# Expert phase of a mixture-of-experts kernel: both inner halves of the second product from split halves, and four places for raw w1 and w3

## The chip, the cores and the metric

The kernel runs on one core of one Trainium2 chip, as one program. The metric is the device time of one execution in microseconds (us); lower is better. Before the change three runs took 2812.67, 2821.01 and 2825.45 us, median 2821.01.

## The reference

A two-layer backbone over 512 latent and 256 context tokens of width 1024. Each layer has an attention mixer and then a mixture of 64 experts with top-8 routing and one shared expert. In layer 0 the experts see 768 tokens, in layer 1 the 512 latent ones. The change touches only the routed experts. The reference sorts the (token, expert) pairs by expert, pads every expert's list to blocks of 128 rows, and computes block by block:

```python
def expert_block(args):
    tok, e = args                 # 128 token numbers of one block, and its expert
    xb = xpad[tok]                # 128 x 1024
    h = jax.nn.silu(xb @ w1[e]) * (xb @ w3[e])    # 128 x 256
    return h @ w2[e]              # 128 x 1024
yb = lax.map(expert_block, (slot_tok.reshape(n_blocks, EBLK), block_e))
routed = jnp.zeros((t + 1, d), xt.dtype).at[slot_tok].add(yb.reshape(n_slots, d) * slot_w[:, None])[:t]
```

All of it is float32. w1 and w3 are 1024 x 256, w2 is 256 x 1024: 1 MB each, 3 MB per expert.

## The kernel before

The expert phase (function `experts`, called once per layer) walks over blocks of 128 rows, expert by expert; the number of blocks is known only at run time, from a table that the router phase leaves in SBUF. Each entry of that table (`code`) holds the block's expert, the expert's order number o, the half of the split weights and the places of the raw ones, and the block's number within its expert; a number of 0 says that the block opens a new expert.

*Splitting.* A float32 matrix is split into a high part, rounded to TensorE's reduced float32 (fp32r), and a low part, the rest, again in fp32r. A product is then three fp32r products: high x high, high x low, low x high. ScalarE makes the high part with a cast, VectorE the low part with a subtraction. So the tiles are raw13 (raw w1, w3, in PARTS = 5 places of 8 KB per partition), w13h and w13l (two halves, one for the expert at work and one for the next), xh and xl (the rows of a block, transposed), raw2 (two halves of raw w2), w2h and w2l, gth and gtl.

*The second product before.* h is 128 x 256, so after the transposition (`turn_gate`) there are two inner halves k = 0 and 1 of 128. Half 0 goes by the split: gth, gtl, w2h, w2l. Half 1 is a plain float32 product from gt, a float32 copy, and raw2. `down` on TensorE issues first the two float32 matmuls of half 1 (512 columns each; the trace shows each as two records), then the index matmuls of a block four ahead (`between`), then waits for w2_lo and issues w2h, w2l and, after gt_lo, the low part of g.

*One step of each engine.* The order within an engine is written out by hand and the loops take two blocks per turn:
- TensorE, step b: `hidden(b)` (16 fp32r matmuls of high parts, with the transposes of the rows of block b+1 and `turn_gate(b-1)` between them, then 8 of the low part of x), then `down(b-1)`.
- ScalarE, step b: `rows_in(b+1)` (xh), `silu(b)`, `split13(b+2)` (four casts, only where block b+2 opens an expert), `rows_out(b-1)`, `next2` (the load of the next w2), `split2(b)` (w2h; waits until `down(b-1)` is through, as there is one w2h), `gate(b)` (gt, gth).
- VectorE, step b: `rows_in(b+1)` (xl), `product(b)`, `choose(b+5)`, `rest13(b+2)` (four subtractions, only for a new expert), `indices(b+4)`, `rest2(b)` (w2l), `gate(b)` (gtl).
- SP: the loads of w1 and w3 (`load13`), in order of the experts. A w1 waits until the w1 before has landed, and until the low parts that were made from its place are done: w13_lo counts four pieces per expert, and with five places w1 of expert o waits for 4(o-2), w3 for 4(o-2)+3.
- GpSimd gathers the rows of a block and scatters its results by indirect DMA.

Nothing else decides the order: each engine works down its list and waits at semaphores. The lines that matter in the trace are 1979 and 1985 (`hidden`), 2005 (float32 half), 1957 (index matmuls), 2012 and 2015 (split half), 2076 and 2181 (w13h, w13l), 2097 and 2200 (w2h, w2l), 2089 and 2090 (gt, gth), 2205 (gtl), 2194 (xl), 2187 (product).

Of the kernel before, what the change touches and what calls it, by code (L numbers as in the profile page):

```python
# [8 lines left out]
F32 = mybir.dt.float32  # L9
F32R = mybir.dt.float32r  # L10
# [3 lines left out]
ALU = mybir.AluOpType  # L14
# [3 lines left out]
P = 128  # L18
D = 1024
# [15 lines left out]
F = 256  # L35
KF = F // P
# [1769 lines left out]
def wait_for(eng, sem, value):  # L1806

    if not isinstance(value, int) or value > 0:
        eng.wait_ge(sem, value)


def experts(nc, s, a, l, n_t, r):
# [4 lines left out]
    PIECE = 4  # L1817
# [5 lines left out]
    with ExitStack() as ctx:  # L1823
        sb = lambda n, sh, dt=F32: ctx.enter_context(nc.sbuf_tensor(f"{n}_{l}", sh, dt))
# [9 lines left out]
        sidx = [sb(f"e_sidx{i}", [P, 1], U32) for i in range(2)]  # L1834
        tok = sb("e_tok", [P, 1])
        ge, g = sb("e_ge", [P, F]), sb("e_g", [P, F])
        gth, gtl = ([sb(f"e_gt{n}{i}", [P, P], F32R) for i in range(2)] for n in "hl")
        gt = [sb(f"e_gt{i}", [P, P]) for i in range(2)]
        w2h, w2l = (sb(f"e_w2{n}", [P, D], F32R) for n in "hl")
        ysb = [sb(f"e_y{i}", [P, D]) for i in range(2)]  # L1840
        psT, psY = ps("e_psT", 1024), ps("e_psY", 1024)
        psH = [ps(f"e_psH{i}", 512) for i in range(2)]
        psG, psI = ps("e_psG", 512), ps("e_psI", 512)
        gathered, stored = ([sem(f"{n}{i}") for i in range(2)] for n in ("gathered", "stored"))
        (w2_in, w13_hi, w13_lo, sel_ready, idx_mm, tok_ready, idx_ready, g_copied, s_copied, xg_clean, xt_mm, x_hi,
         x_lo, h_mm, e_ready, g_ready, gt_mm, gt_ready, gt_hi, gt_lo, y_mm, y_ready, pool_clear, sp_clear, act_clear, w2_hi, w2_lo) = (sem(n) for n in (
             "w2_in", "w13_hi", "w13_lo", "sel_ready", "idx_mm", "tok_ready", "idx_ready", "g_copied", "s_copied",
             "xg_clean", "xt_mm", "x_hi", "x_lo", "h_mm", "e_ready", "g_ready", "gt_mm", "gt_ready", "gt_hi", "gt_lo", "y_mm", "y_ready",
             "pool_clear", "sp_clear", "act_clear", "w2_hi", "w2_lo"))
        w13_in = [sem(f"w13_in{u}") for u in range(2)]  # L1850
        slots, slots_in = sb("slots", [P, P * (KMAX + 1)]), sem("slots_in")
# [24 lines left out]
        @block.sync  # L1876
        def _(sp):
            def load13(o):

                load = load_at(sp, o)  # L1880
                e = expert_of(load)
                for u, w in enumerate((w1, w3)):
                    wait_for(sp, w13_in[u], 16 * o)
                    sp.sem_inc(sp_clear, 1)
                    wait_for(sp, w13_lo, PIECE * (o - 2) + 3 * u)
                    sp.sem_inc(sp_clear, 1)
                    sp.dma_start(raw13[:, bass.DynSlice(part_of(load, u), 1), :, :].rearrange("p o k n -> p o (k n)"),
                                 w[bass.DynSlice(e, 1)].rearrange("e p n -> p e n")).then_inc(w13_in[u], 16)
# [61 lines left out]
        def _(pe):  # L1950
            def index(b, par, code):

                e = expert_in(code)
                pe.wait_ge(sel_ready, b + 1)
                wait_for(pe, idx_ready, b)
                for t in range(n_t):
                    mm = nc.tensor.matmul(psI[:, 0:6], sel[par][:, t, :], r.tab[:, t, bass.DynSlice(e, 1), :],
                                          start=(t == 0), stop=(t == n_t - 1))
                mm.then_inc(idx_mm, 1)
# [29 lines left out]
            def turn_gate(b):  # L1989

                pe.wait_ge(g_ready, b + 1)
                wait_for(pe, gt_lo, b)
                wait_for(pe, gt_ready, b)
                for k in range(KF):
                    tr = nc.tensor.transpose(psG[:, k * P:(k + 1) * P], g[:].rearrange("a (p k) -> a k p", k=KF)[:, k, :], s.ident[:])
                tr.then_inc(gt_mm, 1)

            def down(b, par, code, between):

                o, half = order_in(code), half_in(code)  # L2000
                pe.wait_ge(gt_ready, b + 1)
                wait_for(pe, y_ready, b)
                pe.wait_ge(w2_in, 16 * o + 16)
                for c in range(2):
                    nc.tensor.matmul(psY[:, c * 512:(c + 1) * 512], gt[par][:], raw2[:, bass.DynSlice(half, 1), 1, c * 512:(c + 1) * 512],  # L2005
                                     start=True, stop=False)
                between()
                pe.wait_ge(gt_hi, b + 1)
                pe.wait_ge(w2_lo, b + 1)
                for w in (w2h, w2l):  # L2010
                    for c in range(2):
                        nc.tensor.matmul(psY[:, c * 512:(c + 1) * 512], gth[par][:], w[:, c * 512:(c + 1) * 512], start=False, stop=False)
                pe.wait_ge(gt_lo, b + 1)
                for c in range(2):
                    mm = nc.tensor.matmul(psY[:, c * 512:(c + 1) * 512], gtl[par][:], w2h[:, c * 512:(c + 1) * 512], start=False, stop=True)  # L2015
                mm.then_inc(y_mm, 1)

            def step(b, m, par, before, code, later, first=False):

                def beside(k):  # L2020
                    turn(b + 1, m, 1 - par, k)
                    if k == 2 and not first:
                        turn_gate(b - 1)

                hidden(b, par, code, beside)
                if first:
                    index(b + 4, par, later)
                else:
                    down(b - 1, 1 - par, before, lambda: index(b + 4, par, later))

            n = pairs(pe)
            code = codes(pe, 0, 6)
# [1 line left out]
                index(b, b % 2, code[b])  # L2034
            for k in range(KD):
                turn(0, 0, 0, k)
            step(0, 0, 0, None, code[0], code[4], True)
            step(1, 1, 1, code[0], code[1], code[5])
            with pe.Fori(0, n - 1) as i:
                code = codes(pe, 2 * i + 1, 7)  # L2040
                step(2 * i + 2, i + 1, 0, code[0], code[1], code[5])
                step(2 * i + 3, i + 2, 1, code[1], code[2], code[6])
            m = ending(pe)
            code = codes(pe, m + 1, 2)
            hidden(m + 2, 0, code[1], lambda k: turn_gate(m + 1) if k == 2 else None)
            down(m + 1, 1, code[0], lambda: None)
            turn_gate(m + 2)
            down(m + 2, 0, code[1], lambda: None)

        @block.scalar  # L2050
        def _(act):
# [33 lines left out]
            def gate(b, par):  # L2085

                act.wait_ge(gt_mm, b + 1)
                wait_for(act, y_mm, b - 1)
                nc.scalar.copy(gt[par][:], psG[:, P:F]).then_inc(gt_ready, 1)  # L2089
                nc.scalar.copy(gth[par][:], psG[:, 0:P]).then_inc(gt_hi, 1)  # L2090

            def split2(b, code):

                act.wait_ge(w2_in, 16 * order_in(code) + 16)
                act.sem_inc(act_clear, 1)
                wait_for(act, y_mm, b)
# [55 lines left out]
        def _(dve):  # L2152
# [261 lines left out]
```

## Time and profile before

| | |
|---|---|
| median of three runs | 2821.01 us (2812.67 to 2825.45) |
| the profiled execution | 2813.77 us, its span 2812.0 us |
| TensorE busy | 2533.6 us, 90% of the span |
| VectorE busy | 1864.7 us, 66% |
| ScalarE busy | 1449.1 us, 52% |
| GpSimd busy | 664.7 us, 24% |
| mean granted TensorE clock | 0.953 |
| DMA | 649.09 MB, mean 231 GB/s |

The span has two expert phases: from about 602 us to 1405 us (layer 0) and from about 1996 us to 2735 us (layer 1). The shares above are averages over these and the attention phases, so a reader goes to stretches within an expert phase. The time of the profiled execution is the span and some 2 us around it. Matmuls are pipelined: their ends are modelled and neighbours overlap, so the cost of one is read from the distance between starts.

### The profile page before, as it was taken

How to read it: one execution, taken by the hardware profiler on the slowest of the kernel's cores; microseconds unless marked ns; L12 is line 12 of the kernel's file. 1: busy time of each engine (PE TensorE's matmuls, PEld its weight loads, DVE VectorE, ACT ScalarE, POOL GpSimd, SP SyncE). 2: the span in 40 equal slices, each digit the busy share in tenths (PEclk: the TensorE clock that was granted, in tenths of full speed). 3: DMA queues.
4: the chain of work that ended last, by engine and by line, in shares of the span. 5: the costliest groups of instructions: out<-in, count | busy, mean ns of one | idle time of the engine just before them, and what ended most of it. 6: DMA issues, size and time to landing. Idle time of an engine off the chain costs nothing. (4 is left out here: it accounts for less than half of the span.)

```text
span 2812.0 us, 53216 instructions
## 1 busy us (share of the span) xinstructions
PE 2533.6 (90%) x11425; PEld 1665.7 (59%) x11426; DVE 1864.7 (66%) x3394; ACT 1449.1 (52%) x2393; POOL 664.7 (24%) x662
## 2 busy tenths in 40 slices
PE   7997999869999999999949998989699999999980
PEld 2433545437777777777614445645377777777760
DVE  3325643638878877877748406934588888886856
ACT  3115642127767766766613205632377777776751
POOL 0000000113334333344300000000134444433423
PEclk9998999979999999999979999999899999999995
DMA  6773010149988988887776201011589989997857
GB/s 262 275 311 77 1 59 31 75 187 375 374 292 321 353 298 292 306 297 269 263 287 253 99 0 63 1 52 68 214 315 347 351 318 344 352 369 268 305 203 306
DMA packets 143850, 649.09 MB, mean 231 GB/s; under 512 B 34224, under 2 KB 41392, under 8 KB 85788
## 3 DMA queue, kind: packets, MB, share of 16 engines
q1 hardware_dynamic: 80700, 424.00, 40.3%
q10 hardware_dynamic: 19552, 137.45, 13.8%
q0 software_dynamic: 43520, 86.68, 8.2%
q8 instruction: 39, 0.64, 0.1%
q14 instruction: 39, 0.32, 0.0%
HBM read 628.00 MB, written 91.31 MB: 256 GB/s over the span
## 5 line engine op out<-in xcount | busy, mean ns | idle before, releaser
L2181 DVE TENSOR_TENSOR e_w13l<-e_raw,e_w13h x512 | 593.1, 1221 | 67.1 <-ACT e_w13h L2076 60.7
L1979 PE MATMUL e_psH<-e_w13h,e_xh 128*128 x1184 | 556.3, 470 | 11.6 <-issue 8.0
L2076 ACT CAST e_w13h<-e_raw x512 | 499.3, 1046 | 87.1 <-issue 64.0
L1979 PE MATMUL e_psH<-e_w13l,e_xh 128*128 x1184 | 470.9, 398 | 0.0
L1966 PE MATMUL e_psT<-ident,e_xg 128*128 128x128 f32 x1184 | 321.6, 274 | 11.4 <-DMA e_xg<-h_rows,e_gidx 10.3
L1985 PE MATMUL e_psH<-e_w13h,e_xl 128*128 x1184 | 307.8, 402 | 0.0
L2005 PE MATMUL e_psY<-e_raw,e_gt 128*128 x592 | 280.6, 597 | 8.5 <-ACT e_gt L2089 8.1
L1921 POOL DMA_INDIRECT y_rows<-e_y,e_sidx x148 | 250.4, 1692 | 136.1 <-POOL e_sidx L1918 126.9
L1918 POOL COPY e_sidx<-e_rows 128x1 uint32 (+1 forms) x148 | 125.5, 848 | 606.6 <-ACT e_y L2110 606.6
L2200 DVE TENSOR_TENSOR e_w2l<-e_raw,e_w2h 128x1024 fp32r<-128x1024 f32 x148 | 181.4, 1226 | 130.0 <-ACT e_w2h L2097 108.6
L1979 PEld LDWEIGHTS e_psH<-e_w13h,e_xh 128*128 128x128 f32 x1184 | 226.2, 191 | 64.6 <-issue 21.2
L1966 PEld LDWEIGHTS e_psT<-ident,e_xg 128*128 128x128 f32 x1184 | 225.0, 190 | 63.7 <-DMA e_xg<-h_rows,e_gidx 11.2
L1985 PEld LDWEIGHTS e_psH<-e_w13h,e_xl 128*128 128x128 f32 x1184 | 211.2, 188 | 43.0
L841 PE MATMUL n_psP<-ring,ho 128*128 128x512 f32 x512 | 225.9, 597 | 6.9 <-issue 3.4
L1979 PEld LDWEIGHTS e_psH<-e_w13l,e_xh 128*128 128x128 f32 x1184 | 227.2, 192 | 5.5
L2194 DVE TENSOR_TENSOR e_xl<-e_psT,e_xh 128x512 fp32r<-128x512 f32 x296 | 190.5, 684 | 52.1 <-issue 37.5
L2104 ACT CAST e_xh<-e_psT 128x512 fp32r<-128x512 f32 x296 | 172.1, 593 | 81.8 <-PE e_psT L1966 66.0
L1911 POOL DMA_INDIRECT e_xg<-h_rows,e_gidx x148 | 178.1, 1203 | 126.1 <-POOL e_gidx L1908 125.2
L2110 ACT ACTIVATE e_y<-e_psY,e_gws 128x1024 f32<-128x1024 f32 x148 | 164.1, 1109 | 80.8 <-PE e_psY L2015 80.8
L2097 ACT CAST e_w2h<-e_raw 128x1024 fp32r x148 | 155.1, 1048 | 77.0 <-issue 73.3
L841 PEld LDWEIGHTS n_psP<-ring,ho 128*128 128x128 f32 x512 | 96.3, 192 | 121.8 <-issue 118.7
L2005 PEld LDWEIGHTS e_psY<-e_raw,e_gt 128*128 128x128 f32 x592 | 112.0, 190 | 93.6 <-issue 81.6
(318 smaller groups left out, 3589.3 us busy)
## 6 DMA issues: line engine op xcount, KB each, us to landing
e_raw<-in_exp_w SPq DMA_DIRECT2D x256, 1024.0 KB
e_raw<-in_exp_w ACTq DMA_DIRECT2D x130, 1024.0 KB
p_lead<-in_ada_w SPq DMA_DIRECT2D x44, 1024.0 KB, 6.4
v<-y_rows SPq DMA_DIRECT2D x54, 512.0 KB, 5.5
f_Y<-y_rows SPq DMA_DIRECT2D x12, 1536.0 KB, 20.2
ring<-in_c_w_in SPq DMA_DIRECT2D x6, 2048.0 KB
ring<-in_sh_w SPq DMA_DIRECT2D x6, 1024.0 KB
h_rows<-r_hrow SPq DMA_DIRECT2D x10, 512.0 KB, 2.6
```

Of the source, the lines that this page charges most:

```text
L841: mm = nc.tensor.matmul(psP[n % 2][:], HT[:, k, t * P:(t + 1) * P], s.ring[:, c % RING, k * 512:(k + 1) * 512], start=(k == 0), stop=(k == ...
L1911: nc.gpsimd.indirect_dma_start(xg[par][:], None, s.hrows[l], bass.IndirectOffsetOnAxis(ap=gidx[par][:, 0:1], axis=0), bounds_check=T, oob_ ...
L1921: nc.gpsimd.indirect_dma_start(y_flat, bass.IndirectOffsetOnAxis(ap=sidx[par][:, 0:1], axis=0), ysb[par][:], None, bounds_check=ROWS * T - ...
L1966: tr = nc.tensor.transpose(psT[:, k * P:(k + 1) * P], column(xg[par][:], k), s.ident[:])
L1979: nc.tensor.matmul(psH[par][:], xh[par][:, k * P:(k + 1) * P], w[:, bass.DynSlice(half, 1), :, k, :], start=(k == 0 and i == 0), stop=False)
L1985: mm = nc.tensor.matmul(psH[par][:], xl[par][:, k * P:(k + 1) * P], w13h[:, bass.DynSlice(half, 1), :, k, :], start=False, stop=(k == KD - 1))
L2005: nc.tensor.matmul(psY[:, c * 512:(c + 1) * 512], gt[par][:], raw2[:, bass.DynSlice(half, 1), 1, c * 512:(c + 1) * 512], start=True, stop= ...
L2076: nc.scalar.copy(w13h[:, bass.DynSlice(half, 1), u, k, :].rearrange("p o k n -> p o (k n)"), raw13[:, bass.DynSlice(parts[u], 1), k, :].re ...
L2104: nc.scalar.copy(xh[par][:, j * 512:(j + 1) * 512], psT[:, j * 512:(j + 1) * 512]).then_inc(x_hi, 1)
L2181: nc.vector.tensor_tensor(low, raw, high.bitcast(F32), ALU.subtract).then_inc(w13_lo, 1)
L2194: nc.vector.tensor_tensor(xl[par][:, c], psT[:, c], xh[par][:, c].bitcast(F32), ALU.subtract).then_inc(x_lo, 1)
L2200: nc.vector.tensor_tensor(w2l[:], raw, w2h[:].bitcast(F32), ALU.subtract).then_inc(w2_lo, 1)
```

## The change

Both inner halves of the second product go by the split. gth and gtl become 256 columns wide and gt goes; w2h and w2l hold both halves of w2 (8 KB per partition each instead of 4). ScalarE casts and VectorE subtracts two pieces of 128 x 1024 per block instead of one, each with its own count on w2_hi and w2_lo. `down` waits for gth and the first piece, issues four matmuls, then the index matmuls, waits for the second piece, four more, waits for gtl, and four more: twelve fp32r matmuls instead of two float32 and six fp32r ones. PARTS goes from 5 to 4, so the raw w1 and w3 have four places; the table's places and the waits of `load13` follow.

```diff
-PARTS = 5
+PARTS = 4
...
-        gth, gtl = ([sb(f"e_gt{n}{i}", [P, P], F32R) for i in range(2)] for n in "hl")
-        gt = [sb(f"e_gt{i}", [P, P]) for i in range(2)]
-        w2h, w2l = (sb(f"e_w2{n}", [P, D], F32R) for n in "hl")
+        gth, gtl = ([sb(f"e_gt{n}{i}", [P, F], F32R) for i in range(2)] for n in "hl")
+        w2h, w2l = (sb(f"e_w2{n}", [P, KF, D], F32R) for n in "hl")
...
-                    wait_for(sp, w13_lo, PIECE * (o - 2) + 3 * u)
+                    wait_for(sp, w13_lo, PIECE * (o - 2) + 3 + u)
...
-            def down(b, par, code, between):
-                o, half = order_in(code), half_in(code)
-                pe.wait_ge(gt_ready, b + 1)
+            def down(b, par, between):
+                pe.wait_ge(gt_hi, b + 1)
                 wait_for(pe, y_ready, b)
-                pe.wait_ge(w2_in, 16 * o + 16)
-                for c in range(2):
-                    nc.tensor.matmul(psY[:, c * 512:(c + 1) * 512], gt[par][:], raw2[:, bass.DynSlice(half, 1), 1, c * 512:(c + 1) * 512],
-                                     start=True, stop=False)
-                between()
-                pe.wait_ge(gt_hi, b + 1)
-                pe.wait_ge(w2_lo, b + 1)
-                for w in (w2h, w2l):
+                for k in range(KF):
+                    pe.wait_ge(w2_lo, KF * b + k + 1)
+                    for i, w in enumerate((w2h, w2l)):
+                        for c in range(2):
+                            nc.tensor.matmul(psY[:, c * 512:(c + 1) * 512], gth[par][:, k * P:(k + 1) * P], w[:, k, c * 512:(c + 1) * 512],
+                                             start=(k == 0 and i == 0), stop=False)
+                    if k == 0:
+                        between()
+                pe.wait_ge(gt_lo, b + 1)
+                for k in range(KF):
                     for c in range(2):
-                        nc.tensor.matmul(psY[:, c * 512:(c + 1) * 512], gth[par][:], w[:, c * 512:(c + 1) * 512], start=False, stop=False)
-                pe.wait_ge(gt_lo, b + 1)
-                for c in range(2):
-                    mm = nc.tensor.matmul(psY[:, c * 512:(c + 1) * 512], gtl[par][:], w2h[:, c * 512:(c + 1) * 512], start=False, stop=True)
+                        mm = nc.tensor.matmul(psY[:, c * 512:(c + 1) * 512], gtl[par][:, k * P:(k + 1) * P],
+                                              w2h[:, k, c * 512:(c + 1) * 512], start=False, stop=(k == KF - 1))
                 mm.then_inc(y_mm, 1)
...
-                nc.scalar.copy(gt[par][:], psG[:, P:F]).then_inc(gt_ready, 1)
-                nc.scalar.copy(gth[par][:], psG[:, 0:P]).then_inc(gt_hi, 1)
+                nc.scalar.copy(gth[par][:], psG[:, 0:F]).then_inc(gt_hi, 1)
...
-                nc.scalar.copy(w2h[:], raw2[:, bass.DynSlice(half_in(code), 1), 0, :].rearrange("p o n -> p (o n)")).then_inc(w2_hi, 1)
+                for k in range(KF):
+                    nc.scalar.copy(w2h[:, k, :], raw2[:, bass.DynSlice(half_in(code), 1), k, :].rearrange("p o n -> p (o n)")).then_inc(w2_hi, 1)
...
-                dve.wait_ge(w2_hi, b + 1)
-                raw = raw2[:, bass.DynSlice(half_in(code), 1), 0, :].rearrange("p o n -> p (o n)")
-                nc.vector.tensor_tensor(w2l[:], raw, w2h[:].bitcast(F32), ALU.subtract).then_inc(w2_lo, 1)
+                for k in range(KF):
+                    dve.wait_ge(w2_hi, KF * b + k + 1)
+                    raw = raw2[:, bass.DynSlice(half_in(code), 1), k, :].rearrange("p o n -> p (o n)")
+                    nc.vector.tensor_tensor(w2l[:, k, :], raw, w2h[:, k, :].bitcast(F32), ALU.subtract).then_inc(w2_lo, 1)
...
-                nc.vector.tensor_tensor(gtl[par][:], psG[:, 0:P], gth[par][:].bitcast(F32), ALU.subtract).then_inc(gt_lo, 1)
+                nc.vector.tensor_tensor(gtl[par][:], psG[:, 0:F], gth[par][:].bitcast(F32), ALU.subtract).then_inc(gt_lo, 1)
```

## Rows read from the trace of the kernel before

**Rows 1.** Stretch of 50 us in layer 1: busy us, granted clock, DMA share, GB/s

```profile
2100.00:2150.00 50.00, 50.00 (x243) 38.31 (x242) 44.12 (x72) 38.70 (x55) 22.42 (x21) 1.00 0.92 334
```

**Rows 2.** Timeline of TensorE, one block of layer 1: start us, us, instructions

```profile
2044.06 0.40 PE L1979 MATMUL e_psH<-e_w13h,e_xh 128*128 x1
...
2050.75 1.88 PE L2005 MATMUL e_psY<-e_raw,e_gt 128*128 x4
2052.47 0.24 PE L1957 MATMUL e_psI<-tab,e_sel 128*128 x4
2052.57 0.71 PE L2012 MATMUL e_psY<-e_w2h,e_gth 128*128 128x512 f32 x2
2053.11 0.62 PE L2012 MATMUL e_psY<-e_w2l,e_gth 128*128 128x512 f32 x2
2053.57 0.62 PE L2015 MATMUL e_psY<-e_w2h,e_gtl 128*128 128x512 f32 x2
2054.03 0.40 PE L1979 MATMUL e_psH<-e_w13h,e_xh 128*128 x1
```

**Rows 3.** Timeline of TensorE, layer 0: first matmuls of two neighbouring blocks

```profile
1108.97 0.40 PE L1979 MATMUL e_psH<-e_w13h,e_xh 128*128 x1
...
1118.99 0.40 PE L1979 MATMUL e_psH<-e_w13h,e_xh 128*128 x1
```

**Rows 4.** Timeline of VectorE, two steps of layer 1; in brackets idle time before

```profile
2041.15 1.29 DVE L2194 TENSOR_TENSOR e_xl<-e_psT,e_xh 128x512 fp32r<-128x512 f32 x2 [1.27 <-issue]
...
2050.12 1.28 DVE L2194 TENSOR_TENSOR e_xl<-e_psT,e_xh 128x512 fp32r<-128x512 f32 x2
...
2053.26 4.63 DVE L2181 TENSOR_TENSOR e_w13l<-e_raw,e_w13h  x4 [0.85 <-ACT e_w13h L2076]
2057.80 0.15 DVE L2164 TENSOR_REDUCE e_tok<-e_psI 128x1 f32<-128x2 f32 x1
...
2058.73 1.23 DVE L2200 TENSOR_TENSOR e_w2l<-e_raw,e_w2h 128x1024 fp32r<-128x1024 f32 x1 [0.15 <-issue]
2059.87 0.29 DVE L2205 TENSOR_TENSOR e_gtl<-e_psG,e_gth 128x128 fp32r<-128x128 f32 x1
2060.42 0.69 DVE L2194 TENSOR_TENSOR e_xl<-e_psT,e_xh 128x512 fp32r<-128x512 f32 x1 [0.26 <-issue]
```

**Rows 5.** Timeline of VectorE, layer 0: xl of two neighbouring steps

```profile
891.54 1.29 DVE L2194 TENSOR_TENSOR e_xl<-e_psT,e_xh 128x512 fp32r<-128x512 f32 x2 [0.95 <-issue]
...
900.76 1.28 DVE L2194 TENSOR_TENSOR e_xl<-e_psT,e_xh 128x512 fp32r<-128x512 f32 x2
```

**Rows 6.** Groups of VectorE instructions: count, busy us, mean ns, idle before

```profile
L2187 DVE TENSOR_TENSOR e_g<-e_ge,e_psH 128x256 f32<-128x256 f32 x148 | 61.5, 416 | 15.3 <-issue 8.0 <-ACT e_ge L2083 7.2
L2205 DVE TENSOR_TENSOR e_gtl<-e_psG,e_gth 128x128 fp32r<-128x128 f32 x148 | 42.0, 284 | 0.0
```

**Rows 7.** Timeline of VectorE: first and last product of 148, and a second block

```profile
629.10 0.42 DVE L2187 TENSOR_TENSOR e_g<-e_ge,e_psH 128x256 f32<-128x256 f32 x1
...
818.35 1.23 DVE L2200 TENSOR_TENSOR e_w2l<-e_raw,e_w2h 128x1024 fp32r<-128x1024 f32 x1 [3.74 <-ACT e_w2h L2097]
...
2722.86 0.42 DVE L2187 TENSOR_TENSOR e_g<-e_ge,e_psH 128x256 f32<-128x256 f32 x1 [1.11 <-ACT e_ge L2083]
```

**Rows 8.** Timeline of ScalarE, one step of layer 1

```profile
2050.95 0.38 ACT L2083 ACTIVATE e_ge<-e_psH 128x256 f32<-128x256 f32 x1 [1.25 <-PE e_psH L1985]
...
2056.72 1.05 ACT L2097 CAST e_w2h<-e_raw 128x1024 fp32r x1
2057.68 0.26 ACT L2089 COPY e_gt<-e_psG 128x128 f32<-128x128 f32 x1
...
2059.08 0.59 ACT L2104 CAST e_xh<-e_psT 128x512 fp32r<-128x512 f32 x1 [0.49 <-PE e_psT L1966]
```

**Rows 9.** Waits of SP's queue in layer 1: total us, times, longest us

```profile
SPq L1884 <- DMA e_raw<-in_exp_w: 346.2, 86, 7.2
SPq L1886 <- DVE e_w13l L2181: 156.8, 52, 14.8
```

More of the change, by code:

```diff
@@ L1845, in experts @@
         (w2_in, w13_hi, w13_lo, sel_ready, idx_mm, tok_ready, idx_ready, g_copied, s_copied, xg_clean, xt_mm, x_hi,
-         x_lo, h_mm, e_ready, g_ready, gt_mm, gt_ready, gt_hi, gt_lo, y_mm, y_ready, pool_clear, sp_clear, act_clear, w2_hi, w2_lo) = (sem(n) for n in (
+         x_lo, h_mm, e_ready, g_ready, gt_mm, gt_hi, gt_lo, y_mm, y_ready, pool_clear, sp_clear, act_clear, w2_hi, w2_lo) = (sem(n) for n in (
              "w2_in", "w13_hi", "w13_lo", "sel_ready", "idx_mm", "tok_ready", "idx_ready", "g_copied", "s_copied",
-             "xg_clean", "xt_mm", "x_hi", "x_lo", "h_mm", "e_ready", "g_ready", "gt_mm", "gt_ready", "gt_hi", "gt_lo", "y_mm", "y_ready",
+             "xg_clean", "xt_mm", "x_hi", "x_lo", "h_mm", "e_ready", "g_ready", "gt_mm", "gt_hi", "gt_lo", "y_mm", "y_ready",
              "pool_clear", "sp_clear", "act_clear", "w2_hi", "w2_lo"))
@@ L1992, in turn_gate @@
                 wait_for(pe, gt_lo, b)
-                wait_for(pe, gt_ready, b)
                 for k in range(KF):
@@ L1996, in turn_gate, with step @@
                 tr.then_inc(gt_mm, 1)
-            def down(b, par, code, between):
-                o, half = order_in(code), half_in(code)
-                pe.wait_ge(gt_ready, b + 1)
+            def down(b, par, between):
+                pe.wait_ge(gt_hi, b + 1)
                 wait_for(pe, y_ready, b)
-                pe.wait_ge(w2_in, 16 * o + 16)
-                for c in range(2):
-                    nc.tensor.matmul(psY[:, c * 512:(c + 1) * 512], gt[par][:], raw2[:, bass.DynSlice(half, 1), 1, c * 512:(c + 1) * 512],
-                                     start=True, stop=False)
-                between()
-                pe.wait_ge(gt_hi, b + 1)
-                pe.wait_ge(w2_lo, b + 1)
-                for w in (w2h, w2l):
+                for k in range(KF):
[8 more added lines that the diff above has]
+                for k in range(KF):
                     for c in range(2):
-                        nc.tensor.matmul(psY[:, c * 512:(c + 1) * 512], gth[par][:], w[:, c * 512:(c + 1) * 512], start=False, stop=False)
-                pe.wait_ge(gt_lo, b + 1)
-                for c in range(2):
-                    mm = nc.tensor.matmul(psY[:, c * 512:(c + 1) * 512], gtl[par][:], w2h[:, c * 512:(c + 1) * 512], start=False, stop=True)
+                        mm = nc.tensor.matmul(psY[:, c * 512:(c + 1) * 512], gtl[par][:, k * P:(k + 1) * P],
+                                              w2h[:, k, c * 512:(c + 1) * 512], start=False, stop=(k == KF - 1))
                 mm.then_inc(y_mm, 1)
-            def step(b, m, par, before, code, later, first=False):
+            def step(b, m, par, code, later, first=False):
                 def beside(k):
@@ L2028, in step @@
                 else:
-                    down(b - 1, 1 - par, before, lambda: index(b + 4, par, later))
+                    down(b - 1, 1 - par, lambda: index(b + 4, par, later))
             n = pairs(pe)
@@ L2036, in _ @@
                 turn(0, 0, 0, k)
-            step(0, 0, 0, None, code[0], code[4], True)
-            step(1, 1, 1, code[0], code[1], code[5])
+            step(0, 0, 0, code[0], code[4], True)
+            step(1, 1, 1, code[1], code[5])
             with pe.Fori(0, n - 1) as i:
-                code = codes(pe, 2 * i + 1, 7)
-                step(2 * i + 2, i + 1, 0, code[0], code[1], code[5])
-                step(2 * i + 3, i + 2, 1, code[1], code[2], code[6])
+                code = codes(pe, 2 * i + 2, 6)
+                step(2 * i + 2, i + 1, 0, code[0], code[4])
+                step(2 * i + 3, i + 2, 1, code[1], code[5])
             m = ending(pe)
-            code = codes(pe, m + 1, 2)
-            hidden(m + 2, 0, code[1], lambda k: turn_gate(m + 1) if k == 2 else None)
-            down(m + 1, 1, code[0], lambda: None)
+            code = codes(pe, m + 2, 1)
+            hidden(m + 2, 0, code[0], lambda k: turn_gate(m + 1) if k == 2 else None)
+            down(m + 1, 1, lambda: None)
             turn_gate(m + 2)
-            down(m + 2, 0, code[1], lambda: None)
+            down(m + 2, 0, lambda: None)
         @block.scalar
```

## The prediction

> **What bounds the kernel now.** I read the page's overview first, then stretches of 50 us, then one block of the expert phase instruction by instruction, on TensorE and then on VectorE. In a stretch of layer 1 TensorE is busy for all 50.00 us at a granted clock of 1.00, VectorE for 44.12, ScalarE for 38.70, and the DMA share is 0.92 [rows 1]. So TensorE sets the pace there, but VectorE has only 5.9 us of 50 to give. The block period is the distance between two equal TensorE instructions: 2054.03 - 2044.06 = 9.97 us in layer 1 [rows 2], 1118.99 - 1108.97 = 10.02 us in layer 0 [rows 3]. There are 148 blocks (77 in layer 0, 71 in layer 1; first and last in [rows 7]). The reader is to see both numbers together: 10 us of TensorE and nearly 9 us of VectorE in the same block.
>
> **The change, part by part.**
>
> *TensorE.* In the block of [rows 2] the two float32 matmuls of the second half (four records) take 2050.75 to 2052.47 = 1.72 us, the index matmuls 0.10, then three pairs in fp32r 0.54, 0.46 and 0.46. A pair at 0.46 is 0.23 for one; the pair behind the index matmuls pays some 0.1 more, and keeps paying it. The change replaces the two float32 matmuls by six in fp32r: 6 x 0.228 = 1.37 us, so 0.35 us per block are saved. The new period, where TensorE alone decides, is 9.62 us (layer 1) and 9.67 (layer 0); over 148 blocks that is -52 us. Were each of the six as slow as the pair behind the index (0.27), 1.62 us would be needed and only 0.10 saved.
>
> *VectorE* gets a second w2l subtraction of 128x1024 in each block, and gtl becomes 256 columns wide. The price of a subtraction is its distance from the next, not its duration: four w13l pieces of that shape run from 2053.26 to 2057.80, so 1.14 us each [rows 4]. For gtl I take the difference between a 256-column and a 128-column instruction, 416 - 284 = 132 ns [rows 6]. Together +1.27 us per block.
>
> A rule of the Trainium skill prices it higher: "VectorE: DVE Perf Modes", section "The TRN2 errata", gives a float32 two-tensor operation of N columns (N + 151)/0.96 ns, so an estimate of 1.22 us for 1024 columns. The trace has that as the duration (1.23), but the next instruction starts after 1.14, so the rows decide; by the page the sum below would be about 9 us worse.
>
> What does a VectorE step take when it waits for nobody? In a block that opens a new expert: from xl at 2041.15 to the next xl at 2050.12, 8.97 us; the next step, 2050.12 to 2060.42, is 10.30 with explicit idle time of 0.85 (waiting for ScalarE's w13h) and 0.26 (loop end), so 9.19 [rows 4]. Mean 9.08. In layer 0 the same distance without a wait is 9.22 (891.54 to 900.76 [rows 5]), 0.25 more. With 1.27 added: **10.35 us (layer 1) and 10.60 us (layer 0), against TensorE's 9.62 and 9.67.** Where one new expert follows another, VectorE becomes the bound, at 0.73 and 0.93 us per block over TensorE's new pace, and slower than today's by 0.38 and 0.58. Of the loop-end gap I count nothing: the sequencer gets there 1.69 us after w2l's start (2058.73 to 2060.42), and two w2l pieces would cover that; were it to stay, it is 0.26 to 0.95 every second step [rows 4, 5].
>
> *Where TensorE waits.* w2l is needed in the `down` of the next step. In [rows 2, 4] `hidden` ends at 2050.75; w13l starts 2.51 after that, w2l 7.98 after; so the first half is ready at 9.12, the second at 10.26. TensorE will want the first at 9.62 and the second at 9.62 + 4 x 0.228 + 0.10 = 10.63. The margin is 0.50 and 0.37 us: I take 0.4 as free lag. (Today the two float32 matmuls stand ahead of that wait; they go.) Behind the waiting instruction on TensorE stands everything, beginning with the index matmuls of a later block.
>
> *When VectorE catches up.* An expert's second block has no w13 pieces (-4.55 us); there VectorE waits for ScalarE's w2h, as 3.74 us at 818.35 [rows 7], and starts the next run without lag. It can't run ahead, since its product waits for TensorE's `hidden`. Following the 148 products and marking whether w13l pieces follow, the runs of new experts are 15, 2, 3, 12, 2, 4, 1, 2, 5, 4, 1, 1, 2, 8 in layer 0 and 6, 21, 21, 1, 2, 1, 10 in layer 1. A run of n costs (n-1) x excess - 0.4:
> layer 0: 48 x 0.93 - 11 x 0.4 = 40.2 us; layer 1: 55 x 0.73 - 5 x 0.4 = 38.2 us.
>
> *ScalarE* gets a second w2h cast (1.05 us), loses the copy of gt (0.26), and casts 256 columns instead of 128 (about 0.12 by the same step as on VectorE): +0.91 per block. It idles 1.25 + 0.49 = 1.74 us per block, waiting for TensorE [rows 8]: hidden, with 0.48 left at a period of 9.62. Without that cover it would cost up to 0.91 a block.
>
> *Loads of w1 and w3.* With four places w1 waits for the third piece of the expert two before, one expert later than now; w3 for the fourth piece instead of the third, 1.14 us later. Behind them on SP's queue stand only later loads. SP's longest wait for a landing is 7.2 us [rows 9], so with about 1.1 us between issues a transfer has landed some 8.3 us after its issue. It is needed two steps later: ScalarE's casts begin 0.8 after its silu at 2050.95 [rows 8], VectorE's pieces end 6.05 after that, at 2057.80 [rows 4]; 2 x 10.35 - 6.05 - some 1.2 of lag = 13.4 us. So 5 us are to spare and I count nothing.
>
> *Ends.* In the first and the last block of a layer nothing covers the second w2h or w2l: 1.1 us each, +4 us over two layers (0 to 6).
>
> **Sum:** 40.2 + 38.2 - 51.8 + 4 = +31 us. The profiled execution took 2813.77 us (span 2812.0), so 2844 by it; the median of the runs shown is 2821.01, 7 us above it, so 2852. I say **2850**. With steps of 8.97 as the base (10.24 and 10.49) the stalls are 32.1 + 35.0, the sum +17; with 0.3 us of loop-end gap left per block they are 54.7 + 54.6, the sum +63. The likeliest case's own range is 2838 to 2884.
>
> **Rivals.**
> *The lag is absorbed.* If VectorE could use the idle time of second blocks freely, only its total would count: layer 0, 64 x 10.60 + 13 x 6.05 = 757 us against 77 x 10.02 = 772; layer 1, 64 x 10.35 + 7 x 5.80 = 703 against 708. That is -19 us: 2802, faster. For it speaks VectorE's idle time at 818.35 [rows 7]; against it that this idle time comes after the run, and the margin of 0.4 us before it. It decides if `down` can be late by several us without `hidden` of the next block being late; on TensorE they follow each other. Chance 0.10. TensorE's full -52 us (2769) needs VectorE steps under 9.6 us; 8.97 without a wait plus 1.27 leaves no room for that (0.02).
> *The loads starve.* Two experts' weights are in flight, so each us by which a landing exceeds its 13.4 costs half a us per expert, 64 us over 128 experts: 2 us late gives 2980. For it: SP already waits for landings 86 times [rows 9] and the DMA share is 0.92 [rows 1]. Against it: 8.3 us where 13.4 are allowed, and 52 waits, 157 us, in which the loads themselves wait for VectorE [rows 9]. It decides above 13.4 us. Chance 0.06.
> *Nothing to see.* The margin is larger than 0.4 in every run (2 us: 16 runs, -26 us), or the gaps of VectorE's step shrink: +0 to +14, so 2821 to 2835. Chance 0.15.
>
> **Chances and range.** About 0.5% (14 us) is what a measurement of this kernel can tell from no change. My forecast with its own range has 0.67, of which 0.02 lies under +14. Faster 0.11, same 0.17, slower 0.72. The range, 2804 to 2885, takes in most of the absorbed lag and the gap at the upper end; the starved loads lie outside.
>
> **What would show it.** Right: in a run of new experts TensorE's period is 10.2 to 10.7 us, with idle time ahead of the second product released by e_w2l; VectorE over 48 us busy in 50; in second blocks the period falls to about 9.6; the four second-product pairs stand at 0.46. Wrong: TensorE busy for 50 of 50 at periods of 9.6 (absorbed), or ScalarE's casts of w13h waiting for DMA (starved). If VectorE's step stays under 10 us with two w2l pieces in it, my step price is wrong.

## The result, and the profile after

The changed kernel takes 2852.13 us (median of four runs, 2849.84 to 2852.42) against 2818.06 (four runs, 2812.67 to 2825.45): ratio 1.0109, 95% interval 1.0087 to 1.0132. Slower by 34 us, or 31 by the interval's middle; the forecast was 2850 and +31. The profiled execution took 2849.84 us, its span 2848.0.

A stretch of 50 us in layer 1 (busy us of TensorE, its weight loads, VectorE, ScalarE, GpSimd; granted clock, DMA share, GB/s), which answers to [rows 1]:

```profile
2140.00:2190.00 50.00, 48.33 (x248) 38.64 (x247) 48.04 (x75) 40.41 (x54) 17.44 (x20) 1.00 0.94 345
```

TensorE was busy for all of it and is no longer; VectorE has gone from 44 to 48. A second product without a wait and then one whole block on TensorE (start us, us, instructions; in brackets the idle time before and what ended it), answering to [rows 2]:

```profile
2205.88 0.63 PE L2004 MATMUL e_psY<-e_w2h,e_gth 128*128 128x512 f32 x2
...
2208.84 0.40 PE L1978 MATMUL e_psH<-e_w13h,e_xh 128*128 x1
...
2216.09 0.70 PE L2004 MATMUL e_psY<-e_w2h,e_gth 128*128 128x512 f32 x2 [0.41 <-DVE e_w2l L2198]
2216.64 0.62 PE L2004 MATMUL e_psY<-e_w2l,e_gth 128*128 128x512 f32 x2
2217.10 0.25 PE L1956 MATMUL e_psI<-tab,e_sel 128*128 x4
2217.22 0.70 PE L2004 MATMUL e_psY<-e_w2h,e_gth 128*128 128x512 f32 x2
2217.76 0.62 PE L2004 MATMUL e_psY<-e_w2l,e_gth 128*128 128x512 f32 x2
2218.22 1.08 PE L2011 MATMUL e_psY<-e_w2h,e_gtl 128*128 128x512 f32 x4
2220.44 0.49 PE L1978 MATMUL e_psH<-e_w13h,e_xh 128*128 x1 [1.14 <-issue]
```

Two things are to be seen: the wait for w2l that was forecast (0.41), and a second gap that was not, 1.14 us ahead of the next block's first matmul. No releaser explains it ("issue": the engine waited for nothing that the profile shows). Such gaps stand only where TensorE's loop turns (one turn takes two blocks), at 59 of the 73 turns. So the periods go up and down. The first matmuls of five neighbouring blocks (the third and fourth have been shown):

```profile
2188.98 0.40 PE L1978 MATMUL e_psH<-e_w13h,e_xh 128*128 x1
2199.11 0.49 PE L1978 MATMUL e_psH<-e_w13h,e_xh 128*128 x1 [0.29 <-issue]
...
2230.16 0.40 PE L1978 MATMUL e_psH<-e_w13h,e_xh 128*128 x1
```

The periods are 10.13, 9.73, 11.60 and 9.72; their mean is (2230.16 - 2188.98) / 4 = 10.30 us. In layer 0 two blocks that wait for nobody, of experts with two blocks, are 1142.27 - 1132.57 = 9.70 us apart [rows 3]:

```profile
1132.57 0.40 PE L1978 MATMUL e_psH<-e_w13h,e_xh 128*128 x1
...
1142.27 0.40 PE L1978 MATMUL e_psH<-e_w13h,e_xh 128*128 x1
```

VectorE beside it, answering to [rows 4]:

```profile
2207.05 1.27 DVE L2191 TENSOR_TENSOR e_xl<-e_psT,e_xh 128x512 fp32r<-128x512 f32 x2
...
2209.18 4.62 DVE L2178 TENSOR_TENSOR e_w13l<-e_raw,e_w13h  x4
2213.72 0.15 DVE L2161 TENSOR_REDUCE e_tok<-e_psI 128x1 f32<-128x2 f32 x1
...
2214.72 2.36 DVE L2198 TENSOR_TENSOR e_w2l<-e_raw,e_w2h 128x1024 fp32r<-128x1024 f32 x2 [0.23 <-issue]
2217.00 0.42 DVE L2203 TENSOR_TENSOR e_gtl<-e_psG,e_gth 128x256 fp32r<-128x256 f32 x1
2217.34 1.28 DVE L2191 TENSOR_TENSOR e_xl<-e_psT,e_xh 128x512 fp32r<-128x512 f32 x2
```

From xl to xl 10.29 us with hardly an idle moment: VectorE's step is as long as TensorE's mean period. Groups of instructions (count, busy us, mean ns, idle us before and what ended it), answering to [rows 6]:

```profile
L1978 PE MATMUL e_psH<-e_w13h,e_xh 128*128 x1184 | 560.4, 473 | 41.8 <-issue 40.5 <-ACT e_xh L2101 1.2
L2198 DVE TENSOR_TENSOR e_w2l<-e_raw,e_w2h 128x1024 fp32r<-128x1024 f32 x296 | 350.2, 1223 | 90.1 <-ACT e_w2h L2094 69.7 <-issue 19.9
L2004 PE MATMUL e_psY<-e_w2h,e_gth 128*128 128x512 f32 x592 | 204.4, 426 | 32.6 <-DVE e_w2l L2198 32.4
L2203 DVE TENSOR_TENSOR e_gtl<-e_psG,e_gth 128x256 fp32r<-128x256 f32 x148 | 61.4, 415 | 0.0
```

The same for TensorE in the kernel before, where L2005 opens the second product:

```profile
L1979 PE MATMUL e_psH<-e_w13h,e_xh 128*128 x1184 | 556.3, 470 | 11.6 <-issue 8.0 <-DVE e_w13l L2181 2.1 <-ACT e_xh L2104 1.5
L2005 PE MATMUL e_psY<-e_raw,e_gt 128*128 x592 | 280.6, 597 | 8.5 <-ACT e_gt L2089 8.1 <-issue 0.4
L2012 PE MATMUL e_psY<-e_w2h,e_gth 128*128 128x512 f32 x296 | 106.9, 442 | 0.6 <-DVE e_w2l L2200 0.3 <-issue 0.3
```

ScalarE still waits for TensorE in nearly each step (146 of 148), 0.82 us here [rows 8], and SP waits longer for VectorE and less for landings [rows 9]:

```profile
2215.72 0.38 ACT L2080 ACTIVATE e_ge<-e_psH 128x256 f32<-128x256 f32 x1 [0.82 <-PE e_psH L1984]
```

```profile
SPq L1883 <- DMA e_raw<-in_exp_w: 316.3, 88, 6.9
SPq L1885 <- DVE e_w13l L2178: 207.6, 62, 13.4
```

### The profile page after: what moved, and what is told of

The parts are those of the page before. It is cut to its first block and busy times, and to the rows that moved or that the text cites. A ratio compares the mean times of both kernels' runs of the same rounds, so it can differ in the third digit from the quotient of the medians.

```text
span 2848.0 us, 53735 instructions
## 1 busy us (share of the span) xinstructions
PE 2514.7 (88%) x11721; PEld 1705.7 (60%) x11722; DVE 2034.2 (71%) x3542; ACT 1567.5 (55%) x2393; POOL 619.3 (22%) x662
## 5 line engine op out<-in xcount | busy, mean ns | idle before, releaser
L1978 PE MATMUL e_psH<-e_w13h,e_xh 128*128 x1184 | 560.4, 473 | 41.8 <-issue 40.5
L2198 DVE TENSOR_TENSOR e_w2l<-e_raw,e_w2h 128x1024 fp32r<-128x1024 f32 x296 | 350.2, 1223 | 90.1 <-ACT e_w2h L2094 69.7
L2094 ACT CAST e_w2h<-e_raw 128x1024 fp32r x296 | 294.4, 1044 | 35.9 <-issue 35.5
L1965 PEld LDWEIGHTS e_psT<-ident,e_xg 128*128 128x128 f32 x1184 | 224.9, 190 | 66.3 <-DMA e_xg<-h_rows,e_gidx 13.5
L1917 POOL COPY e_sidx<-e_rows 128x1 uint32 (+1 forms) x148 | 103.7, 701 | 639.2 <-ACT e_y L2107 639.2
L2004 PE MATMUL e_psY<-e_w2h,e_gth 128*128 128x512 f32 x592 | 204.4, 426 | 32.6 <-DVE e_w2l L2198 32.4
L1920 POOL DMA_INDIRECT y_rows<-e_y,e_sidx x148 | 172.0, 1162 | 136.1 <-POOL e_sidx L1917 108.3
L1910 POOL DMA_INDIRECT e_xg<-h_rows,e_gidx x148 | 168.4, 1138 | 126.1 <-POOL e_gidx L1907 126.1
L2101 ACT CAST e_xh<-e_psT 128x512 fp32r<-128x512 f32 x296 | 165.6, 592 | 51.8 <-PE e_psT L1965 46.0
L2004 PE MATMUL e_psY<-e_w2l,e_gth 128*128 128x512 f32 x592 | 187.5, 398 | 0.0
```

Of the source, the lines that this page charges most:

```text
L1910: nc.gpsimd.indirect_dma_start(xg[par][:], None, s.hrows[l], bass.IndirectOffsetOnAxis(ap=gidx[par][:, 0:1], axis=0), bounds_check=T, oob_ ...
L1920: nc.gpsimd.indirect_dma_start(y_flat, bass.IndirectOffsetOnAxis(ap=sidx[par][:, 0:1], axis=0), ysb[par][:], None, bounds_check=ROWS * T - ...
L1965: tr = nc.tensor.transpose(psT[:, k * P:(k + 1) * P], column(xg[par][:], k), s.ident[:])
L1978: nc.tensor.matmul(psH[par][:], xh[par][:, k * P:(k + 1) * P], w[:, bass.DynSlice(half, 1), :, k, :], start=(k == 0 and i == 0), stop=False)
L2004: nc.tensor.matmul(psY[:, c * 512:(c + 1) * 512], gth[par][:, k * P:(k + 1) * P], w[:, k, c * 512:(c + 1) * 512], start=(k == 0 and i == 0 ...
L2094: nc.scalar.copy(w2h[:, k, :], raw2[:, bass.DynSlice(half_in(code), 1), k, :].rearrange("p o n -> p (o n)")).then_inc(w2_hi, 1)
```

## The experiments

Theory A is the prediction's: in runs of new experts VectorE's step sets the pace. Its rivals name ScalarE, the loads, and, once the gap at the loop's turn was seen, TensorE's own queue. All ratios are to the kernel before, run on the same chip (medians 2820.15 to 2824.05).

**One piece less on each engine, the places alone.** Each with a short edit of the changed kernel (the third of the kernel before):

```diff
# no_low2: VectorE makes one low piece of w2, TensorE uses it for both halves
-                for k in range(KF):
+                for k in range(1):
...
# no_high2: ScalarE casts one high piece of w2, which serves for both halves
-                for k in range(KF):
+                for k in range(1):
...
# places4
-PARTS = 5
+PARTS = 4
-                    wait_for(sp, w13_lo, PIECE * (o - 2) + 3 * u)
+                    wait_for(sp, w13_lo, PIECE * (o - 2) + 3 + u)
```

> The kernel after, but VectorE makes only the first w2l piece of each block and TensorE uses it for both inner halves (the second half's low part is left out of the result). All else stays: twelve fp32r matmuls, both w2h casts on ScalarE, four places. Theory A (VectorE's step is the bound): its step in a run of new experts falls from 10.25 to 9.1 us in layer 1 and from 10.53 to 9.4 in layer 0, TensorE sets the pace again at 9.62 and 9.67, idle time ahead of the second product goes, and the time is that of the kernel before less 52 us and plus some 4: 2765 to 2780, ratio about 0.983. Rival B (ScalarE's second cast) and rival C (the later loads): nothing changes, 2845 to 2855. Rival D (TensorE's own gap at the turn of its loop, 1.1 us every second block in the trace after, stays without VectorE's lag): period 10.2, so about 2830 or more.

> The kernel after, but ScalarE casts only the first w2h piece, and VectorE and TensorE use it for both halves (the second half's own high part is left out of the result). VectorE still does two subtractions. Theory A: ScalarE had idle time per block, so no change: 2843 to 2855. Rival B: ScalarE's 0.95 us per block come back, up to 100 us in the runs: below 2800.

> The kernel before with four places for raw w1 and w3 and the waits of the kernel after, nothing else. Theory A: loads land some 5 us before they are needed, so no change against before: ratio 0.998 to 1.002. Rival C (the loads starve): most of the +31 us shows here: ratio 1.005 to 1.011.

Measured: no_low2 2809.29 us, 0.9958 [0.9940, 0.9975]; no_high2 2847.36, 1.0091 [1.0068, 1.0114]; places4 2822.22, 1.0006 [0.9991, 1.0021]. VectorE's second piece is worth 43 us (2852.13 - 2809.29) and turns slower into faster; ScalarE's is worth nothing that can be told from the changed kernel's 1.0109, and the places nothing. But A had promised 2765 to 2780 for no_low2. A part of what kept it from there (22 of some 30 to 44 us) stands in the group of a block's first matmuls, and it isn't that VectorE was full, as it was busy for some 45 of 50 us there:

```profile
L1978 PE MATMUL e_psH<-e_w13h,e_xh 128*128 x1184 | 558.1, 471 | 22.2 <-DVE e_w13l L2180 15.5 <-issue 6.6
```

The w13l named here is a later block's; its own had long been made. Gaps of 0.2 to 1.4 us stood at 32 of the 73 turns of the loop.

**GpSimd makes one of the two low pieces.**

```diff
+            def low2(b, code):
+                pool.wait_ge(w2_hi, KF * b + 1)
+                raw = raw2[:, bass.DynSlice(half_in(code), 1), 0, :].rearrange("p o n -> p (o n)")
+                nc.gpsimd.tensor_tensor(w2l[:, 0, :], raw, w2h[:, 0, :].bitcast(F32), ALU.subtract).then_inc(w2_lop, 1)
```

> The kernel after, with the low part of the first half of w2 made by GpSimd, ahead of its gather and scatter of the same step; VectorE makes the other half, which TensorE now uses first. Nothing is left out. Theory A: VectorE's step falls by 1.14 us, TensorE sets the pace at about 9.65: 2765 to 2785, faster than both kernels by 1 to 2%. Its risk is GpSimd: one piece should take about 2.7 us there, as its additions of that size in the last phase, from some 7 us after a hidden product's end to 9.8, where TensorE wants it at 10.6; if it comes 1 us late, every block takes 1 us more, 2870 or above. Rivals B and C: no gain, 2845 to 2855.

Measured: 2923.67 us, 1.0372 [1.0345, 1.0399], far from A's 2765 to 2785; its risk had said 2870 or above. The first fence has the groups, the second a moment of both engines:

```profile
L2214 DVE TENSOR_TENSOR e_w2l<-e_raw,e_w2h 128x1024 fp32r<-128x1024 f32 x148 | 374.1, 2528 | 158.6 <-ACT e_w2h L2110 151.0 <-issue 7.3
L1917 POOL TENSOR_TENSOR e_w2l<-e_raw,e_w2h 128x1024 fp32r<-128x1024 f32 x148 | 363.9, 2459 | 402.7 <-ACT e_w2h L2110 402.7
```

```profile
2201.37 2.39 POOL L1917 TENSOR_TENSOR e_w2l<-e_raw,e_w2h 128x1024 fp32r<-128x1024 f32 x1 [2.77 <-ACT e_w2h L2110]
...
2202.26 2.58 DVE L2214 TENSOR_TENSOR e_w2l<-e_raw,e_w2h 128x1024 fp32r<-128x1024 f32 x1 [0.47 <-ACT e_w2h L2110]
```

VectorE's piece took 2.53 us instead of 1.22. It began 0.89 after GpSimd's and ended at 2204.84, 1.08 after GpSimd's end: about its own time, as if it had stood still until GpSimd was through. It is the same in 147 of the 148 steps, where VectorE's piece ended 1.08 to 1.09 us after GpSimd's. In the one step left VectorE came after GpSimd had ended (1139.77 + 2.43 = 1142.20), and its piece took 1.23:

```profile
1139.77 2.43 POOL L1917 TENSOR_TENSOR e_w2l<-e_raw,e_w2h 128x1024 fp32r<-128x1024 f32 x1 [1.20 <-ACT e_w2h L2110]
...
1144.13 1.23 DVE L2214 TENSOR_TENSOR e_w2l<-e_raw,e_w2h 128x1024 fp32r<-128x1024 f32 x1 [0.17 <-issue]
```

So the work was moved and the time was not. The Trainium skill, "SBUF — State Buffer", section "SBUF: two separate sides", says that GpSimd and a VectorE instruction with two SBUF inputs lock the same port pair and the loser blocks fully; these rows agree.

**VectorE's load without TensorE's saving; half the saving; longer turns.** places4_low2 is places4 with a second subtraction into a tile that nobody reads. half_cols is the changed kernel with the second half split for 512 of its 1024 columns only. The last two, after_turn4 and no_low2_turn4, take four blocks per turn of TensorE's loop.

```diff
# places4_low2
+                nc.vector.tensor_tensor(w2x[:], raw, w2h[:].bitcast(F32), ALU.subtract)
...
# half_cols, in down
+                nc.tensor.matmul(psY[:, 512:1024], gt[par][:], raw2[:, bass.DynSlice(half, 1), 1, 512:1024], start=True, stop=False)
+                between()
...
-                        for c in range(2):
+                        for c in range(2 - k):
...
# after_turn4, no_low2_turn4
-            with pe.Fori(0, n - 1) as i:
-                code = codes(pe, 2 * i + 2, 6)
+            with pe.Fori(0, (n - 1) >> 1) as i:
+                code = codes(pe, 4 * i + 2, 8)
```

> The kernel before, with four places for raw w1 and w3, and with a second subtraction of 128x1024 on VectorE behind the first in every block, into a tile that nobody reads; TensorE and ScalarE have the work of the kernel before. So VectorE's load of the change comes without TensorE's saving. Theory A: VectorE's step is 10.12 us in layer 1 and 10.40 in layer 0 (the measured 10.25 and 10.53 less 0.13, as gtl stays narrow), against TensorE's 9.97 and 10.02; the two float32 matmuls stand ahead of the wait for w2l again, so a run of new experts absorbs about 2.2 us instead of 0.4 before TensorE waits: only the four longest runs lose, about 1 to 3 us each. Sum +7: 2828 us (2821 to 2838). Rival B (a further VectorE piece costs what taking it out of the changed kernel gave, 43 us, whatever the lag): 2855 to 2865. Rival C (VectorE's load has nothing to do with the loss): 2821, with VectorE under 48 us busy in 50.

> The changed kernel, but the second inner half goes by the split for its first 512 output columns only; the other 512 stay one float32 product, issued first in the second product as before the change. Nothing is left out. Per block TensorE swaps one float32 matmul of 512 columns (0.86 us, half of 1.72) for three in fp32r (0.68), so its period is 9.80 in layer 1 and 9.85 in layer 0; VectorE's second piece has 512 columns instead of 1024, so its step is 0.57 us under the changed kernel's: 9.68 and 9.96. Theory A (VectorE's step sets the pace where it is longer than TensorE's period): only layer 0 has an excess, 0.11 x 48 = 5 us, TensorE gains 148 x 0.18 = 26: 2800 us (2792 to 2808), faster than before. Rival D (whenever TensorE's waits end late, it loses about 1 us more at each turn of its loop, so a VectorE step near the period already costs): some 25 us on top, 2818 to 2830, no gain. Rival E (the unused part of TensorE's saving is lost to something else than VectorE, as in the run without VectorE's second piece): 2805 to 2815.

> The changed kernel with TensorE's loop taking four blocks per turn instead of two (a pair that is left over is done behind the loop); nothing else differs, the other engines keep two blocks per turn. TensorE's gap of 0.8 to 1.4 us at each turn then comes half as often. Theory A (the gap lies inside the time by which VectorE is late anyway): no change, 2845 to 2857. Rival D (the gap is added to VectorE's lateness): 55 turns of some 0.85 us halved, 2852 - 23 = 2829.

> As the run in which VectorE makes only the first low piece of w2 (the second is left out and TensorE uses the first for both halves), with TensorE's loop taking four blocks per turn. There TensorE still lost 26 us at the turns of its loop, at about every second one. Theory A as it now stands (the loss belongs to TensorE's own loop turn, in its sequencer): half of it or more comes back, 2809 - 13 = 2796 (2785 to 2800). Rival D (the loss comes from the turn of VectorE's or ScalarE's loop, which also take two blocks, or from row gathers): 2805 to 2813, with gaps of the same size now also in the middle of TensorE's four blocks.

Measured: places4_low2 2861.77 us, 1.0151 [1.0119, 1.0182]; half_cols 2834.06, 1.0044 [1.0027, 1.0061]; after_turn4 2863.51, 1.0149 [1.0118, 1.0180]; no_low2_turn4 2824.24, 1.0010 [0.9990, 1.0029]. None of the four came out as A had it: 2821 to 2838 was expected for the first, 2792 to 2808 for the second, 2845 to 2857 and 2785 to 2800 for the long turns. Of the rivals' figures only B's for the first was met (2855 to 2865), and B does not say why; all others were passed on the slow side. VectorE first, then TensorE, in places4_low2:

```profile
2183.18 0.28 DVE L2206 TENSOR_TENSOR e_gtl<-e_psG,e_gth 128x128 fp32r<-128x128 f32 x1
```

```profile
2185.72 0.62 PE L2015 MATMUL e_psY<-e_w2h,e_gtl 128*128 128x512 f32 x2
2186.68 0.49 PE L1979 MATMUL e_psH<-e_w13h,e_xh 128*128 x1 [0.34 <-issue]
```

gtl, the last thing that TensorE waits for in a block, is ready at 2183.46 and used 2.26 us later: that wait costs nothing. Yet the next block's first matmul is 0.34 late, 3.22 us after gtl; at the turns of the stretch from 2150 to 2350 it comes 3.0 to 3.3 us after it. That points to some 3 us of work of TensorE's own queue behind that wait (argued here; the next runs test it). In [rows 2, 4] gtl ends at 2060.16, 3.84 ahead of the next first matmul (2054.03 + 9.97 = 2064.00), which hid it. The longer turn did not help, so the number of turns alone isn't the price. What else differs is the number of table entries that a turn loads into registers: six in the changed kernel, seven in half_cols and places4_low2, eight in the two long ones, where a gap was larger (after_turn4):

```profile
2229.25 0.49 PE L1978 MATMUL e_psH<-e_w13h,e_xh 128*128 x1 [1.49 <-DVE e_w13l L2184]
```

**The register loads moved.** The turn loads one entry, the others are loaded behind the eighth matmul of the first block, while TensorE has work queued:

```diff
+                    if k == 4 and fetch:
+                        more.extend(fetch())
...
-                code = codes(pe, 2 * i + 2, 6)
-                step(2 * i + 2, i + 1, 0, code[0], code[4])
-                step(2 * i + 3, i + 2, 1, code[1], code[5])
+                code = codes(pe, 2 * i + 2, 1)
+                code = step(2 * i + 2, i + 1, 0, code[0], None, fetch=lambda: codes(pe, 2 * i + 3, 5))
+                step(2 * i + 3, i + 2, 1, code[0], code[4])
```

> As the run with four places and a second, unused subtraction on VectorE, but at the turn of its loop TensorE's queue loads one entry of the table of blocks into a register instead of seven; the seven are loaded in the middle of the first block of the turn, behind eight of its matmuls. Nothing else differs. In the run without this TensorE lost 0.2 to 0.5 us (up to 2 us) at each turn, 33 us in all, the next block's first matmul coming 3.0 to 3.3 us after VectorE's last result. Theory F (the loads at the turn are what TensorE's queue still has to do after its last wait): most of it comes back, 2862 - 25 = 2837 (2828 to 2845). Rival G (the jump of the loop, or the supply of instructions behind it, is the cost): no change, 2855 to 2870.

> As the run in which the second half goes by the split for 512 of its 1024 output columns, with the same move of TensorE's register loads (one at the turn, seven in the middle of a block). Theory F: the turns' gaps of 0.2 to 0.7 us go, 2834 - 22 = 2812 (2803 to 2820), faster than the kernel before. Rival G: 2828 to 2840.

> The changed kernel with TensorE's register loads moved in the same way (one entry at the turn of the loop, five more in the middle of the first block). Theory A with F (VectorE's step of 10.2 us sets the pace; the loads are the turn's gap): the gaps at the turns go but become waits for VectorE's w2l; only what the gaps cost VectorE comes back, 55 turns by 0.1 to 0.4 us: 2852 - 12 = 2840 (2832 to 2848), still slower than before. Rival D (the gap is added to VectorE's lateness): 2852 - 46 = 2806. Rival G (the jump is the cost): 2848 to 2857.

> The kernel before with only TensorE's register loads moved (one entry at the turn of its loop, seven in the middle of the first block); second product, places and the other engines as before. A control: how much of the gain of the half-split run with this move comes from the move alone. The trace of before loses 8 us at the turns of TensorE's loop, nearly all of it at eight turns, and nothing at the others, since VectorE's last result lies 3.8 us ahead. Theory F: about 6 us come back, 2824 - 6 = 2818 (2812 to 2824), so that the larger part of the 15 us of the half-split version is the split's. Rival H (the loads cost TensorE's queue time in every block, whatever VectorE does): 2805 to 2812, and the half split itself then gains nothing.

Measured: places4_low2_few 2834.23 us, 1.0048 [1.0028, 1.0067]; half_cols_few 2808.74, 0.9956 [0.9937, 0.9976]; after_few 2841.44, 1.0073 [1.0047, 1.0099]; before_few 2814.71, 0.9981 [0.9963, 1.0000]. Theory F (the register loads at the turn are what the queue still has to do) hit all four, and D and G are out. H, by which the half split itself gains nothing, was asked in before_few alone: its 2805 to 2812 was missed by 3 us. The groups of after_few, then of half_cols_few:

```profile
L1978 PE MATMUL e_psH<-e_w13h,e_xh 128*128 x1184 | 556.6, 470 | 2.6 <-ACT e_xh L2106 1.5 <-issue 1.0
...
L2004 PE MATMUL e_psY<-e_w2h,e_gth 128*128 128x512 f32 x592 | 209.7, 436 | 56.1 <-DVE e_w2l L2203 53.5
```

```profile
L1979 PE MATMUL e_psH<-e_w13h,e_xh 128*128 x1184 | 556.5, 470 | 10.3 <-issue 7.1 <-ACT e_xh L2112 1.1 <-DVE e_g L2195 1.1
```

In after_few the gap at the turn is gone (41.8 to 2.6 us) and the wait for w2l has taken over most of it (32.6 to 56.1): VectorE's step has the same median as without the move (10.28 us from gtl to gtl in layer 1, 10.55 in layer 0), and now sets the pace alone. places4_low2_few has come into the range that A gave for places4_low2 (2834.23 in 2821 to 2838), and half_cols_few to the edge of A's for half_cols (2808.74, 2792 to 2808). half_cols_few beats both kernels, by 0.44% and by some 1.5%. How much of it is the half split is not settled: the move alone gives 0.19%, and the two intervals overlap. In the two profiled executions the expert phases, from the first matmul of a layer's first block to that of its last, are equally long (1461.6 and 1461.5 us over both layers), so the traces show no gain of the half split over the move.

## Why the prediction was right

*TensorE's saving.* Forecast 0.35 us per block and 9.62 and 9.67 us; the second product now takes 2208.84 - 2205.88 = 2.96 us where it took 3.28, so 0.32, and blocks that wait for nobody take 9.64 and 9.70. 148 x 0.32 = 47 us, not 52.

*VectorE's step.* Forecast 10.35 and 10.60; from gtl to gtl the median of the steps with w13l pieces is 10.28 (62 of them; 10.20 and 10.30 alternate) and 10.55 (61). TensorE's mean period of 10.30 and VectorE's 48.04 us in 50 are signs that the prediction had named. The two w2l pieces take 2217.00 - 2214.72 = 2.28 us, 1.14 each, the spacing of [rows 4]. The gap ahead of xl, at VectorE's loop end, was all but hidden: 7.4 us in the whole trace, 37.5 before.

*Stalls.* Forecast 78.4 us. The idle times that are listed do not hold all of the loss, as the matmuls behind a gap are also further apart (2220.44 to 2220.77, 0.33 us, where it is 0.23 without a gap). So periods are summed, from the first matmul of a layer's first block to that of its last (76 periods in layer 0, 70 in layer 1), and compared with as many undisturbed ones (10.02 and 9.97 before, 9.70 and 9.64 after):

| profiled execution | layer 0, us | layer 1, us | both | undisturbed | lost |
|---|---|---|---|---|---|
| before | 771.1 | 704.0 | 1475.1 | 1459.4 | 15.7 |
| changed | 787.1 | 718.5 | 1505.6 | 1412.0 | 93.6 |
| before_few | 762.8 | 698.7 | 1461.5 | 1459.4 | 2.1 |
| after_few | 781.2 | 713.1 | 1494.3 | 1412.0 | 82.3 |

The change loses 93.6 - 15.7 = 78 us more and saves 47: +31 here, the forecast. That it fits so well has some luck in it: with the measured steps the prediction's formula gives 48 x 0.85 + 55 x 0.64 - 16 x 0.4 = 69.6 us instead of 78.4, and the saving was 4 us too large as well; the ends, which are in these 78 us in part, fill some of the difference.

The place was not foreseen. Of 63 us that TensorE idles in these stretches ahead of the second product and of a block's first matmul, 40 lie at the turn of its loop, whose queue the prediction did not look at. But the turn is not where the cost comes from. With the loads moved in both kernels the gaps there are gone and the change costs no less: 1494.3 - 1461.5 = 33 us here, or 0.92% (1.0073 / 0.9981; 26 us, 17 to 35 by the two intervals). A gap at the turn stands, for the greater part, in the place of a wait for w2l that would come without it. One run shows this, and the free margin of 0.4 us with it: 21 steps with w13l pieces in layer 1 and the one behind them without, from the first matmul of the first to that of the step after the last. In the changed kernel they lie between

```profile
2107.48 0.40 PE L1978 MATMUL e_psH<-e_w13h,e_xh 128*128 x1
...
2333.08 0.40 PE L1978 MATMUL e_psH<-e_w13h,e_xh 128*128 x1
```

and in after_few between

```profile
2100.41 0.40 PE L1978 MATMUL e_psH<-e_w13h,e_xh 128*128 x1
...
2325.09 0.40 PE L1978 MATMUL e_psH<-e_w13h,e_xh 128*128 x1
```

These 22 periods take 225.60 and 224.68 us, where 22 x 9.64 = 212.08 would be undisturbed: 13.5 lost with the gaps, 12.6 without them, and 20 x 0.64 - 0.4 = 12.4 by the formula. So VectorE's step, as the prediction had it, is the cause. Two runs without these sums agree: without VectorE's second piece the kernel is faster than before, and its second piece alone, without any change to TensorE's matmuls, makes the kernel before slower, by 1.5%, or by 0.7% with the loads moved in both (1.0048 / 0.9981).

*ScalarE, loads.* Both counted at nothing, and both shown by a run of their own.

*Ends.* Forecast +4 (0 to 6). A layer's second period grew from 12.00 to 13.62 us and from 11.95 to 13.65, the wait of its last second product from 3.8 to 5.0: together +5.8. The second periods had a mean granted clock of 0.88 after the change and of 1.00 before it, so not all of it need be the second pieces'.

*Range.* By its own terms the two other sums of the prediction are +19 and +62, not +17 and +63; nothing hangs on it.

*Rivals.* The absorbed lag (2802) needed TensorE busy throughout; it was busy for 48.3 of 50. Starved loads would have shown as DMA waits of ScalarE's w13h casts, of which the whole trace has 17.8 us. "Nothing to see" needed a margin well over 0.4 us, which the run of 21 steps does not show, or shorter gaps in VectorE's step: the step came out 0.05 to 0.07 us under the forecast, and that is worth some 6 us.

Open is what in no_low2 holds the rest of TensorE's saving: it has not been run with the loads moved. Nor is it known what one register load costs: the gap does not grow evenly with their number, and in layer 1 of the changed kernel it is short (0.2 to 0.5 us) and long (0.9 to 1.3) mostly by turns. The trace has no records of the loads themselves, so it is not shown either whether their own time counts or the number of instructions that stand between the last wait and the next matmul.

## What to carry to other kernels

An engine at nine tenths of the bound's pace is the next bound: add the new work to its step by spacing, not by its share of the span. Sum the periods of whole runs rather than the idle times listed, and compare kernels that differ in the change alone: a gap that a fix removes can come back as another wait. Then look at what the bound engine's own queue must still do after its last wait in a loop body, since a wait that ends in time for the matmuls can end too late for the register loads of the next turn. Those loads can be moved to a place where work is queued.

## What the runs showed that was not expected

With six register loads at its loop's turn TensorE's next first matmul came 2.1 to 3.2 us behind VectorE's last result (turns with a gap in layer 1 of the changed kernel), and moving all but one of six or seven away took 11 to 28 us out of three kernels in which VectorE is late, and 8 out of the kernel before. And two subtractions of the same shape on VectorE and GpSimd at once took 2.53 and 2.46 us, where VectorE alone needs 1.22: moving half of a full engine's work to the other gained nothing here.
